# Layer-1 attention without row passes in its order, its output projection in the denominators' bank, the logarithm table loaded early, the last rows at once

## What was changed

The order inside layer 1's attention is written anew: the projection steps `wo` come first in a turn, `vc` follows its `vb` directly, and the `res` steps move out of the attention (`res` 0 stands between the last two projections, `res` 1 to 3 behind the transposes). All `nrm` steps of layer 1's first norm run on VectorE. Both halves of `wo` in layer 1 use PSUM bank 7, where the denominators of `va` go, instead of banks 4 and 5, which `sc` uses. A new step `lw` takes the logarithm of one column on ScalarE ahead of the first scores. At the end of the last job the four `res` steps stand among the eight steps kept back from job 14, ahead of the transposes, instead of behind them.

```diff
--- before.py
+++ after.py
@@ -125,7 +125,7 @@
     if kind == "tr":
         return key[2] % 2 == 1
     if kind == "nrm":
-        return key[2] % 2 == 0
+        return key[2] % 2 == 0 and not (layer_of(key[0]) and key[1] == 1)
     if kind in ("v", "hp"):
         return key[1] % 2 == 0
     return key[1] % 2 == 1
@@ -235,27 +235,27 @@
     out += [(("k1", j, m), 0.9) for m in range(2)]
     out += [(("v1", j, t), 0.7) for t in range(NT)]
     out += [(("bo", j, t), 0) for t in range(NT)]
+    out.append((("lw", j), 0))
     nu = 2 * NT
     for u in range(nu + 1):
-        if u < nu:
-            out.append((("sc", j, u, 0), 1.2))
-        if u:
-            out += [(("va", j, u - 1), 1.0), (("vb", j, u - 1), 0)]
         if u > 2:
             t, half = (u - 3) // 2, (u - 3) % 2
             out.append((("wo", j, t, half), 0.2))
             if half:
                 out.append((("rst", j, 1, t), 0))
             elif t:
-                out += [(("nrm", j, 1, t - 1), 0), (("res", j, 1, t - 1), 0)]
+                out.append((("nrm", j, 1, t - 1), 0))
+        if u < nu:
+            out.append((("sc", j, u, 0), 1.0 if u > 2 else 1.8))
         if u:
-            out.append((("vc", j, u - 1), 0))
+            out += [(("va", j, u - 1), 1.0), (("vb", j, u - 1), 0), (("vc", j, u - 1), 0)]
         if u < nu:
-            out.append((("sc", j, u, 1), 1.1))
+            out.append((("sc", j, u, 1), 1.0))
     out.append((("kv", j), 0))
-    last = wo_steps(j, NT - 1)
-    last[0] = (last[0][0], 1.5)
-    return tail_steps(j, out + last)
+    out += [(("wo", j, NT - 1, 0), 1.5), (("nrm", j, 1, NT - 2), 0), (("res", j, 1, 0), 0), (("wo", j, NT - 1, 1), 0.7)]
+    out += [(("rst", j, 1, NT - 1), 0), (("nrm", j, 1, NT - 1), 0)]
+    out += [(("tr", j, 1, q), 0.5 if q else 3.0) for q in range(4)]
+    return out + [(("res", j, 1, t), 0) for t in range(1, NT)]
 
 
 def woven(main, side, ahead):
@@ -325,9 +325,11 @@
                     casts += 1
         out += woven(main, side, 3)
     assert casts == L1_N
-    last = [s for s, _ in post_steps(NJ - 1)]
+    last = [s for s, _ in post_steps(NJ - 1) if s[0] != "res"]
+    rows = [("res", NJ - 1, 2, t) for t in range(NT)]
+    held = [s for s, _ in held]
     at = last.index(("tr", NJ - 1, 2, 0))
-    return out + last[:at] + [s for s, _ in held] + last[at:]
+    return out + last[:at] + rows[:2] + held[:4] + rows[2:] + held[4:] + last[at:]
 
 
 def unit_of(step):
@@ -396,7 +398,7 @@
 PE_SEMS = ["up", "dn", "tr", "gt", "pj", "hp", "gkl", "da", "v", "q", "k", "ra", "ab", "kh", "c1", "c2", "ot", "wo", "q1", "k1", "v1", "sc", "va"]
 DVE_SEMS = ["ini", "up", "dn", "bst", "mv", "nmr", "nrm", "tr", "gt", "pj", "gb", "hc", "hp", "gkl", "db", "v", "q", "k", "rb", "ab", "sf", "og", "ot",
             "wo", "q1", "v1", "sc", "vd", "vc", "car"]
-ACT_SEMS = ["ini", "relu", "up", "lnv", "rst", "nrm", "tr", "res", "gt", "hc", "hp", "da1", "da", "dx", "db", "v", "ra", "kh", "ssq", "lns", "c1", "sb", "ot", "k1", "sc", "vl", "vb"]
+ACT_SEMS = ["ini", "relu", "up", "lnv", "rst", "nrm", "tr", "res", "gt", "hc", "hp", "da1", "da", "dx", "db", "v", "ra", "kh", "ssq", "lns", "c1", "sb", "ot", "k1", "sc", "lw", "vl", "vb"]
 POOL_SEMS = ["ini", "rm", "res", "dc", "rb", "bo", "kv"]
 
 
@@ -522,6 +524,7 @@
         rstd = [sb(f"rstd{c}", [128, NT], F32) for c in range(2)]
         nmr = [sb(f"nmr{c}", [128, NT], F32) for c in range(2)]
         ebl = [sb(f"ebl{c}", [128, 4, NT], F32) for c in range(2)]
+        warm = sb("warm", [128, 1], F32)
         ssq = sb("ssq", [128, 4], F32)
         lns = sb("lns", [128, 4], F32)
         rinv = sb("rinv", [128, 4], F32)
@@ -592,7 +595,7 @@
             elif k in ("c2", "va"):
                 side[step] = 6
             elif k == "wo":
-                side[step] = (4 if layer_of(step[1]) else 6) + step[3]
+                side[step] = 7 if layer_of(step[1]) else 6 + step[3]
 
         def bank_of(step):
 
@@ -1413,6 +1416,11 @@
                             act.wait_ge(S["pe_sc"], N(*step))
                         for hl in range(2):
                             act.activation(out=p_blk(c, u, kt, hl), in_=ps[b0 + hl][:], func=AF.Exp).then_inc(S["act_sc"], 1)
+                    elif kind == "lw":
+                        _, j = step
+                        if due("act_lw", N("lw", j) - 1):
+                            act.wait_ge(S["act_lw"], N("lw", j) - 1)
+                        act.activation(out=warm[:], in_=esink[:, 0:1], func=AF.Ln).then_inc(S["act_lw"], 1)
                     elif kind == "vb":
                         _, j, u = step
                         dn = fbuf[(u % 2) * 2]
```

## The computation

```python
def swa_mixer(x, w_qkv, b_qkv, sinks, w_out, b_out):
    qkv = x @ w_qkv + b_qkv                    # 16 query heads, 4 key/value heads of 64
...
    scores = jnp.einsum('bnqhgd,bnjhd->bnhgqj', q, k_band) * (hd ** -0.5)
...
    pr = jnp.exp(scores - m)
    denom = jnp.sum(pr, axis=-1, keepdims=True) + jnp.exp(sink - m)
    out = jnp.einsum('bnhgqj,bnjhd->bnqhgd', pr / denom, v_band)
...
    return out @ w_out + b_out
...
for i in range(DEPTH):
    mix = gla_mixer(...) if i % 2 == 0 else swa_mixer(...)
    h = layer_norm(DEEPNORM_ALPHA * h + mix, ln1_g[i], ln1_b[i])
    h = layer_norm(DEEPNORM_ALPHA * h + sqrelu_mlp(h, mlp_w_up[i], mlp_w_down[i]), ln2_g[i], ln2_b[i])
    gate = jax.nn.sigmoid(h @ ple_w_gate[i] + ple_b_gate[i])
    h = h + gate * (p[i] @ ple_w_proj[i])
```

## Baseline

| what | value |
|---|---|
| time, median of 3 runs | 3254.28 us (3247.22 to 3632.89) |
| profiled execution | 3254.18 us; span of its slowest core 3252.7 us |
| spans of the 8 cores | 3236.0 to 3252.7 us |
| TensorE busy | 3109.0 us (96%) |
| VectorE, ScalarE, GpSimd busy | 1475.4, 1565.4, 857.8 us |
| mean granted TensorE clock, core 7 | 0.980 |
| granted clock in 1700-1750, 1900-1950, 2250-2300, 2450-2500 us | 0.93, 0.93, 0.93, 0.97 |
| DMA busy share in 2450-2500 us | 0.29 |
| ScalarE table loads at the denominators' logarithm (L1421) | 8, of 1283 ns |

### One profiled run, no edit

The page is one execution under the profiler, slowest core; times in us unless marked ns, Lnnn a source line. Parts: engine busy times, 40 slices in busy tenths (PEclk is TensorE's granted clock), DMA queues, the critical chain, the costliest instruction groups (busy, mean ns, idle before and its releaser), DMA issues.

```text
span 3252.7 us, 47692 instructions; the slowest of 8 cores (3236.0 to 3252.7 us)
## 1 busy us (share of the span) xinstructions
PE 3109.0 (96%) x15968; PEld 1438.8 (44%) x15968; DVE 1475.4 (45%) x2372; ACT 1565.4 (48%) x2804; POOL 857.8 (26%) x526
## 2 busy tenths in 40 slices
PE   6889999999999999999999999999999989999998
PEld 2444444454444544445434444344444434444343
DVE  3540446355453553535445353544535344353515
ACT  2564435546465463644545444354544445454353
POOL 2230215023151231512314133140412314141213
PEclk9889999999999999999999999999999999999999
DMA  9859966869778697884735646273463626446342
GB/s 193 192 119 191 266 213 174 208 178 250 198 194 216 176 246 194 199 221 164 234 104 183 203 148 212 100 231 129 157 206 134 222 92 217 155 149 222 110 163 94
DMA packets 91342, 590.28 MB, mean 181 GB/s; under 512 B 10496, under 2 KB 11008, under 8 KB 31232
## 3 DMA queue, kind: packets, MB, share of 16 engines
q1 hardware_dynamic: 76176, 483.73, 44.5%
q0 software_dynamic: 14928, 103.49, 17.9%
HBM read 583.18 MB, written 93.85 MB: 208 GB/s over the span
## 4 chain that ended last, share of the span: by engine, by line
PE 82%; DVE 6%; issue 5%; ACT 4%; DMA 2%; POOL 1%; DVEq 0%; ACTq 0%; another core or an unknown queue 0%; POOLq 0%
PE ps L645 25%; PE ps L662 23%; PE ps L871 6%; PE ps L692 5%; PE ps L884 3%; PE ps L777 3%; PE ps L767 3%; PE ps L757 3%; PE ps L677 2%; DMA ring<-ws 2%; PE ps L706 1%; ACT ar L1415 1%; PE ps L944 1%; DVE h L1155 1%; DVE ar L1198 1%
## 5 line engine op out<-in xcount | busy, mean ns | idle before, releaser
L645 PE MATMUL ps<-xT,ring 128*128 128x512 bf16 x4096 | 958.9, 383 | 0.4 <-ACT xT L1271 0.4
L662 PE MATMUL ps<-ring,ar 128*128 128x512 bf16 x4096 | 948.2, 380 | 0.0
L1509 POOL TENSOR_TENSOR h<-h,lnr_sb 128x1024 f32<-128x1024 f32 x128 | 311.8, 2436 | 1392.7 <-ACT h L1284 1380.9
L645 PEld LDWEIGHTS ps<-xT,ring 128*128 128x128 bf16 x4096 | 397.7, 99 | 467.6 <-issue 46.2
L662 PEld LDWEIGHTS ps<-ring,ar 128*128 128x128 bf16 x4096 | 387.5, 98 | 462.6 <-issue 40.1
L1235 ACT ACTIVATE tmpa<-ps 128x512 f32<-128x512 f32 x512 | 302.3, 591 | 389.4 <-PE ps L645 388.9
L1512 POOL TENSOR_TENSOR h<-h,lnr_sb 128x1024 f32<-128x1024 f32 x128 | 320.8, 2506 | 18.6 <-POOL h L1509 0.4
L973 DVE TENSOR_TENSOR ar<-tmpa,ps 128x512 bf16<-128x512 f32 x128 | 87.8, 686 | 403.3 <-ACT tmpa L1235 402.9
L871 PE MATMUL ps<-ring,xT 128*128 128x512 bf16 x1024 | 253.1, 397 | 15.0 <-DMA ring<-ws 7.5
L1239 ACT ACTIVATE ar<-tmpa 128x512 bf16<-128x512 f32 x384 | 242.0, 630 | 36.1 <-ACT tmpa L1235 1.1
L692 PE MATMUL ps<-ring,xT 128*128 128x512 bf16 x1024 | 242.4, 381 | 3.2 <-DVE xT L1013 2.0
(11 more groups left out here) (131 smaller groups left out, 3252.4 us busy)
## 6 DMA issues: line engine op xcount, KB each, us to landing
ring<-wsb SPq DMA_DIRECT2D x354, 1024.0 KB, 7.3
lnr_sb<-lnr POOLq DMA_DIRECT2D x32, 1024.0 KB, 9.2
ring<-ws POOLq DMA_DIRECT2D x26, 1024.0 KB, 17.8
wsb<-ring SPq DMA_DIRECT2D x26, 1024.0 KB, 14.7
wsb<-ws POOLq DMA_DIRECT2D x23, 1024.0 KB, 14.4
h<-x SPq DMA_DIRECT2D x32, 512.0 KB, 12.6
hmid<-h SPq DMA_DIRECT2D x32, 512.0 KB, 7.1
h<-hmid SPq DMA_DIRECT2D x32, 512.0 KB, 10.8
```

The source lines that it names most:

```text
L645: ins = pe.matmul(ps[b][:], lhsT=wt[:, ((m % 4) * 8 + kc) * 128:((m % 4) * 8 + kc + 1) * 128], rhs=xT[c][:, kc, :], start=(kc == 0), stop= ...
L662: ins = pe.matmul(ps[b][:], lhsT=blk(c, kk)[:, tile_of(t)], rhs=wt[:, half_of(kc)], start=(kk == 0), stop=(kk == 31))
L1509: pool.tensor_tensor(out=h_tok[c][:, t, :], in0=h_tok[c][:, t, :], in1=lnr[:, 0, :], op=ALU.mult).then_inc(S["pool_rm"], 1)
```

## Timing with the edit

New time over old: 0.9932, so faster.

The changed kernel takes 0.9932 of the time before (95% interval 0.9915 to 0.9949), 22 us less where 40 us were forecast. On the same scale that is 3232 us, inside the stated range; the median of its six runs is 3231.66 us. (Some executions of either kernel ran with one die at a lower clock and some per cent longer; ratios and traces here are of the others, in which the changed kernel took 3227.61 to 3232.10 us and the one before 3247.22 to 3257.84 us.)

A forecast was written before the change was run, and what follows sets the result against it. The prediction took TensorE, busy 96% of the span, as the bound. Its terms, 25 + 8 + 3 + 3 + 10 - 12 + 3 = 40 us, took 3254 to 3214 us, range 3190 to 3243.

The forecast's parts named there:

- the stated range: Whole kernel: 3190 to 3243 us around the predicted 3214 us; faster by over 2% was given 0.09, within 2% 0.89.
- Row passes ahead of the exponentials make the stalls: Layer 1's attention: taking row passes out returns about 25 us on the mask multiply and about 8 of 25.5 on exponentials.
- The clock: Layer 1's attention stretches, clock reading 0.93 to 0.97: fewer gaps should return part of it, about 10 us.
- the new turn, counted as a gain: Layer 1's attention: a score step no longer waits for the projection's eviction, 3 us gained.
- The early table load: Logarithm's table load, 1.28 us eight times in front of an already waiting normaliser: about 3 us gained.
- The burst of row passes behind the transposes: 15 us of row passes per group delay the row table's reload and slow VectorE's copies: about 12 us lost in all.
- The strongest way to a slower kernel: Gated sums wait for late rows in every group, 8 us each, few stalls removed: 3290 us; slower by over 2% 0.02.
- The last rows: Last stretch: starting GpSimd's passes some 8 us earlier exposes the gate matmuls, which then set the end: about 3 us gained.

## Review

### Why the prediction was right in direction and wrong in size

**What the outcome is made of.** The change took 22 us off (ratio 0.9932, 0.9915 to 0.9949); forecast were 40. The main cause of the gain is that the row passes of the layer norm left layer 1's attention: this part alone, with the bf16 copy on VectorE as in the change, gives 0.9845 (0.9826 to 0.9865), 50 us. On top of that the new turn of the attention (projection first, in the denominators' bank, the quotient directly behind its inverse, the logarithm's table loaded early, other gaps) lengthens the stretch from the first to the last score matmul from about 1374 to about 1391 us, 17 us, and the last rows at once lengthen the end by 10 us. 50 less 17 less 10 is 23 us. So it is in part luck that the time lay inside the stated range: a gain larger than forecast and two costs that were forecast as gains partly cancelled.

**Row passes ahead of the exponentials make the stalls: right, and more than was forecast.** The prediction held that row passes on ScalarE delay the exponentials and that GpSimd's slow the mask multiply; it took 25 us back on the mask and 8 us, a third, on the exponentials. With the row part alone TensorE's 31.5 us of waits on the mask multiply fell to 4.5 and its 25.5 us on the exponentials to 12.3 (the row steps and the copy were moved together, so their shares are open), and the mask multiply's mean, 887 ns before, is 691 ns in the whole change. The Trainium skill, "GPSIMD Engine Reference", section 8 (Key points), says that GpSimd shares its SBUF interfaces with VectorE and contends with VectorE instructions that have two SBUF inputs or run in a 2-port mode. The traces agree for the mask multiply, which reads two SBUF tensors: 0.69 us alone and up to 1.98 us beside GpSimd.

**The clock: right in kind, too small in size.** Forecast were 10 us back. The stretch from the first to the last score matmul, times one minus its mean granted clock, gives 18.8 us before and 3.4 us after (medians of the eight cores), so about 15 us. (This is an upper bound, as it counts the low clock also where TensorE is idle.) The windows of 4 us around the stall at 2482 us of the kernel before show how a wait leads there:

```profile
2474.00:2478.00 4.00, 4.00 (x20) 1.00 0.73 262
2478.00:2482.00 4.00, 1.16 (x6) 1.00 0.00 0
2482.00:2486.00 4.00, 3.43 (x13) 0.57 0.00 0
2486.00:2490.00 4.00, 3.09 (x15) 1.00 0.00 0
```

The columns are the window, its length, TensorE's busy time and matmuls, its clock, and the DMA share and rate. After 3.41 us without a matmul the clock is near its lower level of 1.2 GHz (0.57 in the mean of 4 us) and four value matmuls take 1.06 us instead of 0.62. TensorE's idle time in the same stretch was 63.2 to 65.2 us before and is 47.6 to 51.5 us after, on the six cores of each run whose matmul records are complete (the other two lack about 130, and their idle time reads higher). So about half of the stretch's 29 us came through the clock and about half through shorter waits. The Trainium skill, "TensorE: Matmul & The Clock Gate", Part 1, says that the throttled state is the default and activity releases it; the rows above agree, with 0.57 behind the wait and 1.00 four microseconds later.

**The step that failed: the new turn, counted as a gain, cost 17 us.** The prediction counted the projection's move to the front of the turn and to the denominators' bank as a gain of 3 us, because the scores no longer wait for its eviction, and did not ask what the projection itself waits for. It multiplies the quotient, and the quotient comes at the end of a chain behind the denominators' matmuls. The trace of the changed kernel shows that chain (core 0):

```profile
2804.54 0.60 PE L951 MATMUL ps<-ar,carry 128*64 128x512 bf16 x4
...
2805.25 0.69 DVE L1209 TENSOR_TENSOR fbuf<-ps,esink 128x512 f32<-128x512 f32 x1 [0.66 <-PE ps L951]
2806.03 0.63 ACT L1429 ACTIVATE fbuf<-fbuf 128x512 f32<-128x512 f32 x1 [2.24 <-DVE fbuf L1209]
2806.75 0.63 ACT L1432 ACTIVATE fbuf<-fbuf 128x512 f32<-128x512 f32 x1
...
2807.49 0.69 DVE L1217 TENSOR_TENSOR xT<-ps,fbuf 128x512 bf16<-128x512 f32 x1 [1.55 <-ACT fbuf L1432]
...
2808.32 1.89 PE L874 MATMUL ps<-ring,xT 128*128 128x512 bf16 x8 [1.03 <-DVE xT L1217]
```

From the end of the denominators' matmuls to the start of the projection it takes 3.2 us: 0.69 us to evict the denominators, two passes of 0.63 us for logarithm and exponential, 0.69 us for the quotient, and gaps. Before, two score steps, the next value step and the MLP steps between them stood over this chain; in the changed turn one MLP step and, most times, one score step are left, 2.2 us of matmuls. TensorE waited for the quotient 36.9 us in 30 waits, against 5.3 us in 6. With the projection put back behind the value step, and its bank kept, this wait went, but 39.1 us for the eviction of the denominators came in its place (ratio 0.9976): in that bank it can stand neither early nor late for free. With the banks alone put back, the wait for the quotient stayed at 33.8 us, 25.4 us for the exponentials came on top, and the ratio was 1.0007. So the shared bank is right for the early place and wrong for the late one. But place and banks together are not the whole of the 17 us: with both put back the stretch was 1389 us, only about 3 us shorter than with both changed, and the ratio 0.9928 is not distinguishable from 0.9932.

**The quotient directly behind its inverse costs as well.** This was not in the prediction. With place and banks both put back the stretch was still 15 us over the row part alone. VectorE then stands at the quotient, waiting for ScalarE, while the finished projection waits behind it in the same queue. The scores waited 12.5 us in 28 waits for that eviction, which the row part alone did not show, and most of 17.5 us for exponentials that stood behind a 1/sigma computed from it. These waits make the quotient's place the likely cause of the 15 us; the gaps between the steps differ as well, and neither was put back alone.

**The early table load: more than was forecast, as far as the traces show.** Forecast were 3 us, from a load of 1.28 us in front of a waiting normaliser. In the row part alone, where the load still stands there, TensorE waits 1.06 to 1.15 us for the exponentials behind it once in each of the eight passes, 9.0 us in all; with the early load these waits are gone, and the eight loads of 1283 ns are still there, ahead of the first scores. The load was not moved alone, so what it gives in time stays open.

**The burst of row passes behind the transposes: right in kind, 12 us forecast, 8.5 us found.** TensorE's wait for the bf16 copy grew from 4.1 to 12.6 us, because the copy of 0.80 us took up to 2.98 us beside GpSimd's row passes. The strongest way to a slower kernel that the prediction named, gated sums that wait 8 us in every group for late rows, did not come: on core 0 VectorE's gated sum waited for rows five times in the whole span, 2.8 us at most.

**The last rows: the wrong sign.** The prediction gave 3 us for starting GpSimd's row passes 8 us earlier, with the gates setting the end. It looked at the row passes and not at what else is in GpSimd's queue. The load of the last embedding stands behind them; it was issued at 3203.56 us, right after the fourth, and TensorE waited 6.7 us for it and then ran at half speed for some microseconds. With the old order of the last rows the end was 10 us shorter on every core; with only the load ahead of the last three row steps it was about 7 us shorter, and the other 3 to 4 us are the transposes, which start later because ScalarE's row passes stand ahead of the gates' activation. In the ratio the old order gave 0.9917 (0.9896 to 0.9938), whose interval overlaps that of the whole change, so the 10 us are read from the stretch.

### What to carry to other kernels

- When a step moves to an earlier place in an in-order queue, sum the chain that makes its operand and compare it with the work that is left in between; here a chain of 3.2 us had 2.2 us of matmuls to hide under, 30 times over, and no gain of the freed bank was left.
- When passes move ahead in one engine's list, look through everything behind them in that queue, small issues of DMAs too: a 0.59 us issue behind 20 us of row passes cost about 7 us at the end, where nothing hides it.
- A change of several parts can hide its own best part: split it. The row passes alone gave 50 us, the whole 22.

### What the hardware showed that was not expected

Few long waits cost TensorE more than many short ones of about the same sum. Between the first and the last score matmul the kernel before had 63.2 to 65.2 us of idle TensorE and 17 to 22 us of clock loss; the changed kernel with its projection put back behind the value step had 62.0 to 65.4 us idle, most of it in 36 waits of 1.1 us, but 0 to 5 us of clock loss, and its stretch was 1401 to 1409 us instead of 1419 to 1425 us (idle time of the six cores with complete records, the rest of all eight). On core 7 of the kernel before, seven of the nine falls of the clock in this stretch came at the eight waits of 3.4 to 3.6 us on the mask multiply and the other two at waits of 1.9 us; on core 0 of the changed kernel the two falls came at waits of 3.1 us for the bf16 copy. At the end of the changed kernel the waits of 2.5 to 6.7 us in close sequence were followed by eight gate matmuls that took 3.62 us instead of 1.89.

VectorE's fp32 to bf16 copy with two per-partition scalars, which has one tensor input, suffered more beside GpSimd's row multiply than the two-input mask multiply did: from 0.80 to 2.98 us against 0.69 to 1.98 us. VectorE's operations that read PSUM kept their 0.67 to 0.69 us beside the same passes.
